# Streaming encoder trunk on eight cores: nine weight blocks stored over four later passes, and tile and row loads begun at fixed places in a pass

## The diff under test

`LATE` has nine blocks in place of three, stored in passes 1, 2 and 3, among them blocks 1 to 4 of the two projections and blocks 15 and 18 of `w_down`, which were cast from DRAM to DRAM before. `DIRECT` has six blocks in place of eight, cut as four, one and one in place of four, two and two. The kind of each use (cast, store, load) is worked out by one function for all blocks. The transposed tile `xT` is loaded at a mark on the second group of four of down's first half, and the row chunks of `x` at a mark on the fourth; before, both were put behind the input projection, except in the first tile.

```diff
@@ -26,8 +26,8 @@
 NBLK = 21
 NB = 4
 NXR = 8
-LATE = {8: 1, 10: 2, 12: 3}
-DIRECT = range(13, 21)
+LATE = {1: 1, 3: 2, 4: 1, 2: 2, 6: 1, 9: 2, 12: 3, 15: 1, 18: 3}
+DIRECT = (13, 14, 16, 17, 19, 20)
 
 P_BIN, P_PSC, P_CB, P_CLG, P_CLB, P_G1, P_B1, P_CW = 0, 12, 16, 20, 24, 28, 36, 44
 NPAR = P_CW + 4 * KC
@@ -857,10 +857,10 @@
                 yield Op(act, ac(T, 1), lambda e: e.activation(out=mx.ap[:, 0:T], in_=o.ap[:, 0:T], func=AF.Identity, bias=0.0,
                                                                scale=pcol(P_PSC, g)), [o, cv["params"]], [mx], 3)
 
-            def xload(self, c):
+            def xload(self, c, after=()):
                 _, n, src, _ = self.chunks[c]
                 x0, x1 = self.x0[c], self.x1[c]
-                yield Op(sp, 0.06, lambda e: e.dma_start(out=x0.ap[0:n, :], in_=src), [], [x0], 3, sem="load", mb=0.53, late=12.0)
+                yield Op(sp, 0.06, lambda e: e.dma_start(out=x0.ap[0:n, :], in_=src), after, [x0], 3, sem="load", mb=0.53, late=12.0)
                 yield Op(pool, ptt(D), lambda e: e.tensor_tensor(out=x1.ap[0:n, :], in0=x0.ap[0:n, :], in1=rows[4][0:n, :], op=ALU.add),
                          [x0, cv["row4"]], [x1], 7)
 
@@ -1060,26 +1060,29 @@
         rbflat = rb[:].rearrange("p a n -> p (a n)")
         for k in (0, 4, 8, 16, 24):
             RB[k].sem2 = dsem()
+        def kind(i, b):
+            k = LATE.get(b, -1 if b in DIRECT else 0)
+            return "load" if i > k else "store" if i == k else "cast"
+
         order = [(None, 0, 0, "xT")]
         for b in range(3):
-            order.append((("f", b), b, 8, "store"))
+            order.append((("f", b), b, 8, "cast" if b in LATE else "store"))
         order.append((None, 1, 0, "xT"))
         for b in range(3, 5):
-            order.append(((0, b), b, t0.nch, "store"))
+            order.append(((0, b), b, t0.nch, "cast" if b in LATE else "store"))
         for i in range(n_ptiles):
             t = tiles[i]
             nx = i > 0 and i + 1 < n_ptiles
             if nx:
-                order.append(((i, 0), 0, 4, "load"))
+                order.append(((i, 0), 0, 4, kind(i, 0)))
             if i:
-                order.append(((i, 3), 3, t.nch, "load"))
-                order.append(((i, 4), 4, t.nch, "load"))
+                order.append(((i, 3), 3, t.nch, kind(i, 3)))
+                order.append(((i, 4), 4, t.nch, kind(i, 4)))
             if nx:
-                order.append(((i, 1), 1, 4, "load"))
-                order.append(((i, 2), 2, 4, "load"))
+                order.append(((i, 1), 1, 4, kind(i, 1)))
+                order.append(((i, 2), 2, 4, kind(i, 2)))
             for b in range(5, NBLK):
-                k = LATE.get(b, -1 if b in DIRECT else 0)
-                order.append(((i, b), b, 4 if b < 13 else t.nch, "load" if i > k else "store" if i == k else "cast"))
+                order.append(((i, b), b, 4 if b < 13 else t.nch, kind(i, b)))
 
         za, zb = [k for k, x in enumerate(order) if x[0] in ((n_ptiles - 1, 3), (n_ptiles - 1, 4))]
         ww = [order[za], order[zb]]
@@ -1110,10 +1113,15 @@
                         yield from t.up(j, (i - 1, 5 + j))
                     for h in range(2):
                         for qd in range(4):
-                            if i == 1 and h == 0 and qd == 0:
-                                t.mark = {(0, k): Val(P(None, f"mark{k}"), INF) for k in (0, 2)}
-                                S.spawn(direct(DIRECT[6:8], [t.mark[(0, 0)]]))
-                                S.spawn(row_loads(nx, n2, [t.mark[(0, 2)]]))
+                            if h == 0 and qd == 0:
+                                t.mark = {(0, k): Val(P(None, f"mark{k}"), INF) for k in (0, 1, 3)}
+                                if i == 1:
+                                    S.spawn(direct(DIRECT[5:6], [t.mark[(0, 0)]]))
+                                if n2:
+                                    S.spawn(n2.xT_load([t.mark[(0, 1)]]))
+                                if nx:
+                                    for c in range(nx.nch):
+                                        S.spawn(nx.xload(c, [t.mark[(0, 3)]]))
                             if nx is None:
                                 pass
                             elif nx is not tz:
@@ -1155,20 +1163,10 @@
                 yield from nx.transposes(3)
                 yield from g
                 if i == 0:
-                    S.spawn(direct(DIRECT[4:6]))
+                    S.spawn(direct(DIRECT[4:5]))
                     continue
                 if i == 4:
                     S.spawn(state_loads())
-                for c in range(n2.nch):
-                    S.spawn(n2.xload(c))
-                if i + 2 < n_ptiles:
-                    S.spawn(tiles[i + 2].xT_load())
-
-        def row_loads(a, b, after):
-            for c in range(a.nch):
-                S.spawn(a.xload(c))
-            yield from b.xT_load(after)
-
         prologue_consts()
         for c in range(4):
             const(f"uh{c}", UH[c], dve, lambda e: e.memset(uext[:, c, 0:PH], 0.0))
```

## The program it belongs to

```python
z = x @ w_in + b_in                       # 1024 -> 1536: u (512), a (512), g (512)
v = a * jax.nn.sigmoid(g)
mix = concat([pool_mixer(u_ext, ...),     # causal means over 2/4/8/16 frames, a 128x128 map per group
              conv_mixer(v_ext, ...)])    # causal depthwise conv of width 31, layer norm, silu
h = layer_norm(DN_ALPHA * x + mix @ w_out + b_out)
f = jnp.square(jax.nn.relu(h @ w_up)) @ w_down
y = layer_norm(DN_ALPHA * h + f)
```

## Baseline

| | us |
|---|---|
| median of 3 runs | 2561.28 (2560.08 to 2562.16) |
| profiled execution | 2560.03 |
| its span, slowest core (core 5) | 2559.0 |
| spans of the 8 cores | 2545.7 to 2559.0 |
| PE (TensorE) busy | 2436.7 (95%) |
| VectorE, ScalarE, GpSimd busy | 1891.6, 1203.9, 1293.4 |

### Profiler output for the unedited kernel

The page is one execution under the profiler, slowest core; times in us unless marked ns, Lnnn a source line. Parts: engine busy times, 40 slices in busy tenths (PEclk is TensorE's granted clock), DMA queues, the critical chain, the costliest instruction groups (busy, mean ns, idle before and its releaser), DMA issues.

```text
span 2559.0 us, 39399 instructions; the slowest of 8 cores (2545.7 to 2559.0 us)
## 1 busy us (share of the span) xinstructions
PE 2436.7 (95%) x11908; PEld 1144.1 (45%) x11908; DVE 1891.6 (74%) x3170; ACT 1203.9 (47%) x1918; POOL 1293.4 (51%) x1055
## 2 busy tenths in 40 slices
PE   4296999999999999999999999999999999999998
PEld 2042444444444444444444444444444444454645
DVE  6894595877959687795968769596876959693851
ACT  4362372644527264452725445272544527263533
POOL 4771173552908255290825529082552908264543
PEclk9597999999999999999999999999999999999999
DMA  9999484664747365464746546474654646474777
GB/s 182 227 133 215 162 208 171 188 210 153 243 146 233 148 200 181 152 226 147 231 148 196 183 150 229 148 231 149 194 185 150 229 148 223 149 221 153 232 239 239
DMA packets 78991, 483.16 MB, mean 189 GB/s; under 512 B 11808, under 2 KB 12064, under 8 KB 29760
## 3 DMA queue, kind: packets, MB, share of 16 engines
q1 hardware_dynamic: 72352, 432.90, 48.4%
q0 software_dynamic: 5712, 45.12, 12.0%
q10 hardware_dynamic: 720, 2.62, 0.3%
HBM read 478.30 MB, written 55.82 MB: 209 GB/s over the span
## 4 chain that ended last, share of the span: by engine, by line
PE 90%; DMA 5%; DVE 2%; issue 2%; ACT 1%; POOL 0%; DVEq 0%; ACTq 0%; POOLq 0%; SPq 0%
PE bank L486 88%; DMA sb_wring<-wblk 2%; DMA sb_wring<-wscr 2%; DVE bank L714 1%; PE bank L940 1%; DMA sb_rb<-wblk 1%; PE bank L809 1%; PE bank L806 1%; DVE sb_stat L1004 0%; DVE sb_xr L1002 0%; ACT sb_mix L842 0%; DVE sb_xr L1044 0%; DVE sb_xr L1047 0%; ACT sb_rb L899 0%; DVE sb_vext L600 0%
## 5 line engine op out<-in xcount | busy, mean ns | idle before, releaser
L763 DVE SCALAR_TENSOR_TENSOR bank<-sb_vext,sb_params,bank 128x512 f32<-128x512 f32 (+1 forms) x1856 | 1169.6, 718 | 0.0
L486 PE MATMUL bank<-sb_wring,sb_rb 128*128 128x512 bf16 (+1 forms) x4160 | 912.8, 381 | 10.7 <-DMA sb_wring<-wscr 10.7
L486 PE MATMUL bank<-sb_hT,sb_wring 128*128 128x512 bf16 (+2 forms) x4320 | 888.0, 368 | 20.4 <-DMA sb_wring<-wblk 14.7
L486 PEld LDWEIGHTS bank<-sb_hT,sb_wring 128*128 128x128 bf16 x4320 | 423.2, 98 | 482.3 <-issue 29.3
L486 PEld LDWEIGHTS bank<-sb_wring,sb_rb 128*128 128x128 bf16 (+1 forms) x4160 | 406.6, 98 | 507.9 <-issue 24.3
L922 POOL TENSOR_TENSOR sb_stat<-sb_stat,sb_cst 128x1 f32<-128x1 f32 x128 | 70.8, 553 | 976.5 <-DVE sb_stat L920 976.5
L977 ACT ACTIVATE sb_rtmp<-bank 128x512 f32<-128x512 f32 (+2 forms) x544 | 308.7, 571 | 187.5 <-PE bank L486 184.9
L978 ACT ACTIVATE sb_rb<-sb_rtmp 128x512 bf16<-128x512 f32 (+2 forms) x544 | 323.3, 604 | 41.0 <-ACT sb_rtmp L977 2.1
L486 PE MATMUL bank<-sb_xT,sb_wring 128*128 128x512 bf16 (+2 forms) x1504 | 317.7, 366 | 0.0
L1002 DVE TENSOR_TENSOR sb_xr<-bank,sb_xr 128x512 f32<-128x512 f32 x130 | 89.6, 689 | 303.6 <-PE bank L486 303.6
L486 PE MATMUL bank<-sb_wring,sb_mix 128*128 128x512 bf16 (+1 forms) x1040 | 231.2, 382 | 13.8 <-ACT sb_mix L857 13.5
(11 more groups left out here) (87 smaller groups left out, 1786.5 us busy)
## 6 DMA issues: line engine op xcount, KB each, us to landing
sb_wring<-wscr SPq DMA_DIRECT2D x335, 1024.0 KB, 5.0
sb_xr<-xp SPq DMA_DIRECT2D x64, 512.0 KB, 8.0
yp<-sb_xr SPq DMA_DIRECT2D x64, 512.0 KB, 7.6
sb_wring<-wblk POOLq DMA_DIRECT2D x15, 1024.0 KB, 18.3
sb_xT<-xpt POOLq DMA_DIRECT2D x14, 1024.0 KB, 12.1
wscr<-sb_wring SPq DMA_DIRECT2D x9, 1024.0 KB, 15.9
wscr<-wblk POOLq DMA_DIRECT2D x8, 1024.0 KB, 28.8
wscr<-sb_rb SPq DMA_DIRECT2D x4, 1024.0 KB, 19.1
```

The lines of the kernel that those rows point to most:

```text
L486: ins = q.eng.matmul(o, l(), r(), start=first and i == 0, stop=last and i == len(items) - 1)
L763: yield Op(dve, tap(Tp), lambda e: e.scalar_tensor_tensor(out=o.ap[:, 0:Tp], in0=src.ap[:, k:k + Tp], scalar=wk, in1=p.ap[:, 0:Tp], op0=AL ...
```

## On the chip

Faster: a run takes 0.53% less time than it did.

The kernel after takes 2549.15 us (median of 6 runs; the kernel before 2561.72); its ratio to the kernel before is 0.9947, 95% interval [0.9935, 0.9959], some 13.6 us less.

What follows compares the result with a forecast made beforehand. Late weights in the first two passes bound what can be won, some 32 us; TensorE is busy throughout a later pass. About 17 us back, 3 us lost: 2561 - 17 + 3 = 2547 us, range 2533 to 2562.

Steps and rivals of the forecast that it cites:

- 17 us less DMA work ahead of the three first waits: Through the first tile's down: four stores (11 us) and two DRAM-to-DRAM casts (14 us) go, two loads become casts.
- The ring's casts stand behind one fewer direct cast: Through the first tile's down: casts the ring waits for queue behind one fewer direct cast; no separate size given.
- The load places relieve the next up stage: Moving tile and row loads into down relieves the up stage holding the fourth wait (4.15 us); no separate gain given.
- 3 us given back in passes 1 to 3: Passes 1 to 3: ten more casts replacing loads and six more stores, 57 us of DMA work, lose 3 us.
- the rival of waits on four casts in a row in pass 1: Pass 1: four late casts holding ring buffers cost 4 to 9 us waits each; time near 2572 us; slower 0.17.

## Looking back

### Why the time came out near the forecast, and the reason did not

The time was forecast at 2547 us and came out at 2549.15, with a ratio of 0.9947 [0.9935, 0.9959]. Direction and size held. The cause given for them did not.

**The main cause** is the place of the four row loads (2 MB) of the first tile's down in the issuing queue. The kernel before begins them at 201.36 us, some 16 us ahead of down itself, when TensorE has just waited 8.55 us for a weight block; the kernel after begins them at the mark on the fourth group of down, behind five ring loads in place of two. With only these four loads put back the kernel takes 1.0005 [0.9996, 1.0014] of the time of before, so all of the gain is gone: the ring load behind them then lands 39.9 us after its issue in place of 20.9, and TensorE waits 19.73 us for it. Moved alone in the kernel before, they give 0.997 [0.9956, 0.9985], some 7.7 us; with the new block schedule (`LATE` and `DIRECT`) the same loads cost about twice that (1.0005 against 0.9947). The Trainium skill, "DMA: Bandwidth & Descriptors", section "Two DMAs through the same engine are not ordered", says that within one queue of one DMA engine descriptors start in order. The landing times agree: the load that was issued at 226.40 us, behind rows issued from 211.93 us that took 44.4 us, came in at 266.3 us.

**"17 us less DMA work ahead of the three first waits": this step failed.** The forecast counted four stores and two casts from DRAM to DRAM fewer, against two loads that become casts, and priced them as if time on busy DMA engines were time of TensorE. The new block schedule alone, with the tile and row loads at their old places, took 1.0006 [0.9995, 1.0017]. The work did go, but the DMA engines stood idle in its place: their share between 95 and 125 us fell from 0.97 and 0.98 to 0.18 and 0.00. For the same schedule made GpSimd issue its four DRAM-to-DRAM casts 13.7 us later (122.62 us, before 108.90), and the ring's casts go out behind them. So the cast of block 11, for which the first wait stands, took as long to land as before (52.1 us before and 52.0 after, means of eight cores). The wait in the first up, forecast to go, stayed: 11.6 us before and 10.6 after, in the mean of the cores. And in the first down the block schedule alone turned two waits of 3.81 and 6.85 us into one of 19.73, behind the row loads in their old place. With the four casts moved forward to 94.97 us and nothing else changed in the kernel after, block 11 landed after 28.2 us, the first up ran without a wait and the kernel took 2534.58 and 2535.20 us, 0.987 of before. That the first wait hangs on when these casts are issued is thus shown, the size only by two executions. What casts at the old 108.90 us would give the new schedule, and casts at 94.97 us the old one, was not tried, so how much the schedule itself is worth without the delay is open.

**"The ring's casts stand behind one fewer direct cast": right, and cancelled.** With blocks 15 and 18 cast from DRAM to DRAM again the ratio is 0.9983 [0.9973, 0.9994], some 9 us worse than the whole change. The seven other late blocks, with the delay of GpSimd's casts that came with them, cost as much: the old block schedule with the loads at the new places gives 0.9943 [0.9925, 0.9961], no worse than the whole change.

**"The load places relieve the next up stage": right, but not only they do.** That up stage lost its wait of 4.15 us and the slow stretch behind it, 6.0 us in all on the slowest core and 2.7 us in the mean of the eight. It runs free with the loads at their new places alone and with the new block schedule alone; with only the first down's rows moved it waits 4.80 us. Which of the stores and casts that left the stage made the difference was not tried.

**What the forecast left out** is what the row loads cost in the first down: some 15 us with the new block schedule. It counted what the change removes, and took a transfer that only moves as neutral there.

**"3 us given back in passes 1 to 3", and the rival of waits on four casts in a row in pass 1: neither came.** The casting queue carried 10.5 MB more, and TensorE waited for no DMA from 255 to 2400 us. The four casts in a row are among the five that GpSimd issued from 268.50 to 304.77 us, and the up behind them begins at 319.66 us and runs 55.42 us without a break. (The passes are 1 to 3; the four of the title are one too many.)

That the number hit was luck: the gain that the forecast expected from less work came, in nearly the same size, from the order of the loads.

### What to carry to other kernels

When a stage is short of DMA, look first at what is queued ahead of the late transfer and when it is needed: 2 MB that are needed only in the output projection, put behind five ring loads, were worth as much as the whole change. Before a saved transfer is counted as time, see whether anything is issued in the gap that it leaves: here the issuer's order moved too, and the gap stayed empty. A change with two parts needs each part run alone: here one part made the gain and the other moved its own waits about. And where eight cores run one program, look at the same wait on all of them: the slowest core before had the shortest first wait of the eight, and set against the slowest core after it shows a growth that the means do not.

### What the runs showed of the hardware

- Nine casts of weight blocks (2 MB of float32 each), issued from 268.50 to 389.44 us in a pass of the kernel after, did not make TensorE wait; the DMA share was 0.93 from 252 to 320 us and 0.78 from 320 to 400.
- Four DRAM-to-DRAM casts begun 28 us earlier (94.97 in place of 122.62 us) took some 20 us off the run (0.987 of before against 0.9947), though they moved the same bytes. The first up took 55.25 us with them, and 73.35 us with the new block schedule alone on the same chip.
- Where the blocks and casts of the first up are as before, the waits on the ring there have a mean over eight cores of 15.9 us in both runs on the experiments' chips (the loads at their new places alone, the first down's rows alone), and of 11.6 us in the kernel before on its own chip; the kernel before itself took some 7 us more on the experiments' chips. Within one run the cores differ as much: 8.55 to 13.21 us, 12.94 to 17.95, and 11.95 to 17.95. That the chip is the cause is not shown.
